# Eight joint transfers of x and Q, halo rows in column tiles, and distances ahead of P

## The chip, the cores and the metric

The kernel runs on the 8 cores of one Trainium2 chip. Each core computes 128 of the 1024 tokens, with no exchange between cores. The metric is the device time of the slowest core, in microseconds.

## What is computed

One layer of a hybrid encoder, in float32, of 1024 tokens and 1024 channels:

```python
h = rms_norm(x, norm1_g)
u, q, k, v = split(h @ w_in)              # 512 | 512 | 128 | 128 columns
a = pool_mixer(u, pool_w, pool_scale)     # trailing means over 2, 4, 8, 16 tokens minus u, a map per group of 128
b = swa_sink_attention(q, k, v, ...)      # 8 query heads, 2 key heads, chunks of 64, window of 128, ALiBi, sinks
x = x + concat(a, b) @ w_out
h2 = rms_norm(x, norm2_g)
x = x + square(relu(h2 @ w_up)) @ w_down  # 4096 hidden columns
```

A core needs, beside its own 128 tokens, the 64 before them for keys and values (KEYS = 192 token columns), and of these the last 15 for the pooling means (HALO = 16).

## The kernel before, in words

**Weights** come in pieces (`PIECES`), each one DMA by SyncE in a written order: Q (4, each joined with a quarter of x in one transfer, `lead`), K (4 of 512 words a partition, for keys and values), P (4 of 1024, for u), O (4 of 2048, w_out), then U and D pieces of the MLP (2048 words, 1 MB). A ring of 8 raw slots holds them. Slots 0 to 2 are first taken by K and P, and the MLP's pieces wait for `w_used`, TensorE's count of pieces it is done with.

**Splits.** TensorE multiplies most weights in three passes of a rounded part and its rest. ScalarE makes the rounded part (`high_part`, L357, and `half_high`, L364, for the two O pieces that are done in halves). DVE subtracts it (`low_part`, L537, `half_low`, L543) and writes the rest over the raw words, in the same slot. x is split in the same way (`x_high`, `x_low`). The function `passes` (L752 to L754) issues the three matmuls. Q alone is multiplied from raw words by plain float32 matmuls, which the profile shows as two records each (L798).

**Front.** For each of four leads ScalarE squares x (L374), DVE multiplies it by the norm's gain (L551), both split it. DVE adds the squares, joins them to one slice (L562), and `sum_squares` (L980) sums over channels on TensorE. Then come K/V, and u for the own rows (`project_u`) and for the halo rows (`project_u_halo`, L788 and L789): x_halo holds the last 16 of the previous 64 tokens, rounded part and rest side by side in 128 columns otherwise zero, so that two matmuls a k-slice do.

**Order.** Each engine runs its queue in the order written by hand. On TensorE: Q, sum_squares, K/V, u(0), halo(0), q transposes, u(1), k transposes, halo(1), bias, scores, u(2), u(3), halo(2), probability transposes and pooling with halo(3) between, `pool_halo`, attend, mix, and the four O pieces. The queries' and keys' inverse roots (`inverse_root`, L321) run on GpSimd, and behind the keys' one GpSimd builds the band matrices of the pooling (L330 to L341) from a row of rates. The distances of ALiBi, the rates, the halo's band and the pooling map lie in one table, `tables`, sent ahead of the last P piece. ScalarE multiplies the distances by the slopes (`scale_distances`, L386).

## Time and profile before

| | |
|---|---|
| median of 3 runs | 152.59 us (152.34 to 152.69) |
| the profiled execution | 152.4 us, its span 150.7 us |
| spans of the 8 cores | 149.1 to 150.7 us |
| TensorE busy | 140.6 us (93%) |
| DVE, ScalarE, GpSimd busy | 114.1, 108.5, 14.2 us |
| the 16 DMA engines | 45.46 MB, 302 GB/s over the span |
| chain that ended last | TensorE 78%, DMA 7%, DVE 6%, ScalarE 4% |

A profile shows one execution on the slowest core. Each row of a timeline gives start, length, engine, line and operation, what is written and read, how many were merged, and in brackets how long the engine idled before and what ended that. PE is TensorE's matmuls, PEld its weight loads, ACT ScalarE, DVE VectorE, POOL GpSimd, SP SyncE. The share of busy time is an average over stages with different limits, so the front (to 50 us) and the MLP have to be read apart.

### The profile page before, as it was taken

The page shows a single profiled execution, that of the slowest core. Times are in us where ns is not written, and L with a number is a line of the kernel's source. Part 1 is how long each engine was busy: PE and PEld are TensorE (multiplying, and loading weights), DVE is VectorE, ACT ScalarE, POOL GpSimd, SP SyncE. Part 2 cuts the span into 40 slices and gives each one's busy share as a digit, 9 for nine tenths or more (in the row PEclk, how much of TensorE's full clock was granted, in tenths as well). Part 3 has the DMA queues.
Part 4 walks back from the last instruction along what each step waited for, and adds up shares of the span by engine and source line. Part 5 has one row for each costly group of instructions (what it writes and reads, how often), then busy time and mean ns, then how long its engine had stood idle before and what let it go on. Part 6 is the DMA issues. An engine that isn't in the chain of part 4 may idle for free.

```text
span 150.7 us, 2193 instructions; the slowest of 8 cores (149.1 to 150.7 us)
## 1 busy us (share of the span) xinstructions
PE 140.6 (93%) x668; PEld 109.4 (73%) x668; DVE 114.1 (76%) x116; ACT 108.5 (72%) x134; POOL 14.2 (9%) x29
## 2 busy tenths in 40 slices
PE   5479999999899899999999999999999999999992
PEld 1033499777676677888888888888888888888892
DVE  0047689458568979999989959959959777974971
ACT  3053697849979997969998697697689669666700
POOL 6000060782000000400000000000000000000000
PEclk9978999999999999999999999999999999999999
DMA  3999999999999999999999999999999999987003
GB/s 92 228 309 292 340 356 327 346 348 325 347 348 344 346 331 348 354 330 333 294 322 311 335 335 357 341 339 333 359 339 346 348 333 348 338 251 233 24 14 125
DMA packets 8218, 45.46 MB, mean 302 GB/s; under 512 B 912, under 2 KB 1168, under 8 KB 4112
## 3 DMA queue, kind: packets, MB, share of 16 engines
q1 hardware_dynamic: 8208, 45.34, 90.1%
q8 instruction: 5, 0.08, 0.2%
q14 instruction: 5, 0.04, 0.1%
HBM read 44.81 MB, written 0.52 MB: 301 GB/s over the span
## 4 chain that ended last, share of the span: by engine, by line
PE 78%; DMA 7%; DVE 6%; ACT 4%; issue 3%; SPq 1%; DVEq 0%; ACTq 0%
PE bank L752 23%; PE bank L754 23%; PE bank L753 22%; DMA lead_s<-lead 7%; PE bank L936 2%; DVE low L537 2%; ACT high L357 1%; DVE s_max L623 1%; PE bank L789 1%; PE bank L788 1%; PE bank L823 1%; DVE x_gain L551 1%; PE bank L843 1%; PE bank L857 1%; ACT x_hi L369 1%
## 5 line engine op out<-in xcount | busy, mean ns | idle before, releaser
L537 DVE TENSOR_TENSOR low<-raw,high 128x2048 fp32r<-128x2048 f32 (+2 forms) x46 | 84.5, 1870 | 11.7 <-ACT high L357 11.5
L357 ACT ACTIVATE high<-raw 128x2048 fp32r<-128x2048 f32 (+2 forms) x46 | 70.9, 1577 | 5.7 <-DMA raw<-w 5.5
L752 PE MATMUL bank<-high,x1T_hi 128*128 128x512 f32 x64 | 25.9, 405 | 0.1
L752 PE MATMUL bank<-high,hT_hi 128*128 128x512 f32 (+1 forms) x68 | 25.7, 378 | 0.0
L754 PE MATMUL bank<-high,hT_lo 128*128 128x512 f32 (+1 forms) x68 | 25.6, 377 | 0.0
L753 PE MATMUL bank<-low,hT_hi 128*128 128x512 f32 (+1 forms) x68 | 25.6, 376 | 0.0
L754 PE MATMUL bank<-high,x1T_lo 128*128 128x512 f32 x64 | 25.0, 391 | 0.0
L753 PE MATMUL bank<-low,x1T_hi 128*128 128x512 f32 x64 | 24.9, 389 | 0.0
L752 PEld LDWEIGHTS bank<-high,hT_hi 128*128 128x128 f32 x68 | 12.8, 188 | 2.3
L753 PEld LDWEIGHTS bank<-low,hT_hi 128*128 128x128 f32 x68 | 12.8, 188 | 2.3
L754 PEld LDWEIGHTS bank<-high,hT_lo 128*128 128x128 f32 x68 | 12.8, 188 | 2.4
L752 PEld LDWEIGHTS bank<-high,x1T_hi 128*128 128x128 f32 x64 | 12.0, 188 | 3.1 <-issue 0.9
L754 PEld LDWEIGHTS bank<-high,x1T_lo 128*128 128x128 f32 x64 | 12.0, 188 | 2.7
L753 PEld LDWEIGHTS bank<-low,x1T_hi 128*128 128x128 f32 x64 | 12.1, 188 | 2.2
L798 PE MATMUL bank<-lead_s,x_gain 128*128 128x512 f32 x16 | 8.9, 718 | 3.3 <-DVE x_gain L551 3.3
L466 ACT ACTIVATE relu<-bank,rinv 128x512 f32<-128x512 f32 x8 | 5.5, 688 | 6.1 <-PE bank L754 6.1
L798 PEld LDWEIGHTS bank<-lead_s,x_gain 128*128 128x128 f32 x16 | 3.4, 223 | 8.9 <-issue 8.9
L476 ACT ACTIVATE hT_hi<-bank 128x512 fp32r<-128x512 f32 x8 | 4.7, 593 | 5.2 <-PE bank L936 5.2
L752 PE MATMUL bank<-high,x_hi 128*128 128x256 f32 (+1 forms) x24 | 8.0, 334 | 0.2 <-issue 0.2
L374 ACT ACTIVATE x_sq<-lead_s 128x384 f32<-128x384 f32 x4 | 2.1, 523 | 7.9 <-DMA lead_s<-lead 7.9
L753 PE MATMUL bank<-low,x_hi 128*128 128x256 f32 (+1 forms) x24 | 7.6, 319 | 0.0
L754 PE MATMUL bank<-high,x_lo 128*128 128x256 f32 (+1 forms) x24 | 7.6, 318 | 0.0
(117 smaller groups left out, 161.3 us busy)
## 6 DMA issues: line engine op xcount, KB each, us to landing
raw<-w SPq DMA_DIRECT2D x32, 1024.0 KB, 11.4
raw<-w SPq DMA_DIRECT2D x12, 512.0 KB, 9.9
lead_s<-lead SPq DMA_DIRECT2D x3, 704.0 KB, 10.6
raw<-w SPq DMA_DIRECT2D x4, 256.0 KB, 13.6
lead_s<-lead SPq DMA_DIRECT2D x1, 721.0 KB, 6.6
x_tok<-x SPq DMA_DIRECT2D x1, 512.0 KB, 26.4
tables_s<-tables SPq DMA_DIRECT2D x1, 480.0 KB, 16.6
y<-x SPq DMA_DIRECT2D x1, 256.0 KB, 2.1
```

Source lines behind the costliest of these rows:

```text
L357: nc.scalar.activation(hi_of(i), raw_of(i), ACT.Copy).then_inc(w_hi, 1)
L369: nc.scalar.activation(x_hi[:, ks, :], x_gain[:, ks, :], ACT.Copy).then_inc(x_hi_ready, 1)
L374: nc.scalar.activation(x_sq[:, ks, :], xT[j], ACT.Square).then_inc(x_sq_ready, 1)
L466: nc.scalar.activation(relu[fb % 2], bank[Z_B[fb % 3]], ACT.Relu, scale=rinv2).then_inc(relu_ready, 1)
L476: nc.scalar.activation(hT_hi[fb % 3], bank[HT_B[fb % 3]].rearrange("p (f n) -> p f n", f=4), ACT.Copy).then_inc(hT_hi_ready, 1)
L537: nc.vector.tensor_tensor(out=lo_of(i), in0=raw_of(i), in1=hi_of(i).bitcast(F32), op=ALU.subtract).then_inc(w_lo, 1)
L551: nc.vector.tensor_tensor(out=x_gain[:, ks, :], in0=xT[j], in1=gain, op=ALU.mult).then_inc(x_gained, 1)
L752: nc.tensor.matmul(out, a_hi, b_hi, start=first, stop=False)
L753: nc.tensor.matmul(out, a_hi, b_lo, start=False, stop=False)
L754: return nc.tensor.matmul(out, a_lo, b_hi, start=False, stop=last)
L798: last = nc.tensor.matmul(bank[Q_B], x_gain[:, k, own], raw_of(i)[:, half_cols(n)], start=k == 0, stop=k == KT - 1)
L936: last = nc.tensor.transpose(bank[HT_B[fb % 3]][:, f * P:(f + 1) * P], hid[fb % 2][:, f * P:(f + 1) * P], ident)
```

## The change

- x and Q come in eight joint transfers, one for each slice of 128 channels. Piece numbers behind Q grow by four: K is 8 to 11, P 12 to 15, O 16 to 19, the MLP from 20.
- Gains and squares are done for each transfer, the splits and the sums of squares still for two slices at once.
- The halo rows of u are computed from raw P words and unsplit x, by four-pass float32 matmuls with 32 tokens as columns (NEAR = 32). Four k-slices go to the four column tiles of a bank, each with its own partial sum, and a second group of four adds the other slices. `pool_halo` sums the four partial results, as its band is repeated four times. x_halo is gone. `sum_squares` writes the scale of the halo rows four times.
- As raw P words must stay, the low parts of P go to slots 6 and 7; pieces 19 and 20, which use these, wait for the near groups.
- Distances and rates are a transfer of their own, `early`, ahead of P. The rest of the tables comes behind P.
- On GpSimd four band copies and a select come ahead of the keys' inverse root. u_own is copied by DVE.
- The queues are written in another order, mix before attend among it.

```diff
-PIECES = [("Q", j, 0, 2 * BANK) for j in range(4)]
+PIECES = [("Q", k, 0, BANK) for k in range(KT)]
...
-LEADS = 4
-X_WORDS = 2 * KEYS
-WHOLE = {AT["Q", j, 0] for j in range(4)}
+LEADS = KT
+X_WORDS = KEYS
+WHOLE = {AT["Q", k, 0] for k in range(KT)}
...
+    return X_WORDS + BANK + (0 if j else N_COLS)
...
+NEAR = 32
+E_DIST, E_RATE, EARLY_WORDS = 0, 2 * P, 3 * P
+T_HALO, T_MAP = 0, GROUPS * HALO
...
     n = RING_START + i - FRONT - slots
     if n < 0:
-        return None
+        return {-2: AT["P", 1, 0], -1: AT["P", 3, 0]}.get(n) if slots == RAW else None
     return (AT["K", 3, 0], AT["P", 1, 0], AT["P", 3, 0])[n] if n < RING_START else i - slots
...
+        P_LOW = {AT["P", j, 0]: (RAW - 2 + j // 2, j % 2 * 2 * BANK) for j in range(4)}
+        def lo_of(i):
+            if i in P_LOW:
+                slot, at_word = P_LOW[i]
+                return low[slot][:, at_word:at_word + width(i)]
+            return in_slot(low, i)
...
             for j in range(LEADS):
                 sp.dma_start(lead[j], lead_d[j]).then_inc(lead_in[j], 16)
-            for i in range(LEADS, FRONT - 1):
+            for i in range(LEADS, FRONT):
+                if i == AT["P", 0, 0]:
+                    sp.dma_start(early, early_d).then_inc(early_in, 16)
                 load_piece(i)
             sp.dma_start(tables, tables_d).then_inc(tables_in, 16)
-            for i in range(FRONT - 1, FIRST_MLP):
+            for i in range(FRONT, FIRST_MLP):
...
             def inverse_root(var, out, n, var_sem, out_sem):
...
-            inverse_root(k_var, k_r, 4, k_var_ready, k_r_ready)
-            pool.wait_ge(tables_in, 16)
+            pool.wait_ge(early_in, 16)
             for g, w in enumerate(WINDOWS):
                 nc.gpsimd.tensor_scalar(out=band[:, g, :], in0=rate, scalar1=1.0 / w, scalar2=None,
                                         op0=ALU.max).then_inc(band_steps, 1)
             pool.wait_ge(band_steps, GROUPS)
             nc.gpsimd.affine_select(out=band, in_=band, compare_op=ALU.is_ge, fill=0.0, base=0,
                                     pattern=[[0, GROUPS], [1, P]], channel_multiplier=-1).then_inc(band_steps, 1)
+            inverse_root(k_var, k_r, 4, k_var_ready, k_r_ready)
             pool.wait_ge(band_steps, GROUPS + 1)
...
-            def halo_high():
-                sc.wait_ge(halo_zero, 1)
-                nc.scalar.activation(x_halo[:, :, CHUNK - HALO:CHUNK], x_gain[:, :, CHUNK - HALO:CHUNK],
-                                     ACT.Copy).then_inc(halo_hi_ready, 1)
...
             def scale_distances(s):
-                sc.wait_ge(tables_in, 16)
+                sc.wait_ge(early_in, 16)
...
             for j in range(LEADS):
                 square_x(j)
-                x_high(j)
-            high_part(4)
-            high_part(5)
-            high_part(6)
+                if j % 2:
+                    x_high(j // 2)
+            high_part(8)
             square_q()
-            high_part(7)
-            halo_high()
-            high_part(8)
             high_part(9)
             high_part(10)
-            square_k()
-            copy_values()
+            high_part(11)
             scale_distances(0)
             scale_distances(1)
+            high_part(12)
+            high_part(13)
+            square_k()
+            high_part(14)
+            copy_values()
+            high_part(15)
             copy_qT()
-            high_part(11)
             copy_kT()
-            half_high(12, 0)
             exponentials(0)
-            copy_u_own()
+            half_high(16, 0)
             exponentials(1)
-            half_high(12, 1)
+            copy_u_halo()
             copy_pT(0)
-            copy_u_halo()
+            half_high(16, 1)
             copy_pT(1)
-            half_high(13, 0)
             copy_pooled()
+            half_high(17, 0)
             b_high()
             a_high()
-            half_high(13, 1)
-            high_part(14)
-            high_part(15)
-            high_part(16)
-            high_part(17)
+            half_high(17, 1)
             high_part(18)
+            high_part(19)
+            high_part(20)
+            high_part(21)
             x1T_high(0)
-            high_part(19)
...
+                nc.vector.tensor_scalar(out=x_gain[:, j, :], in0=xT[j], scalar1=cols[:, C_G1 + j:C_G1 + j + 1],
+                                        scalar2=None, op0=ALU.mult).then_inc(x_gained, 1)
...
-            def halo_low():
-                dve.wait_ge(halo_hi_ready, 1)
-                near = slice(CHUNK - HALO, CHUNK)
-                nc.vector.tensor_tensor(out=x_halo[:, :, 2 * CHUNK - HALO:2 * CHUNK], in0=x_gain[:, :, near],
-                                        in1=x_halo[:, :, near].bitcast(F32), op=ALU.subtract).then_inc(halo_lo_ready, 1)
...
+            def copy_u_own():
+                dve.wait_ge(u_own_done, 1)
+                dve.wait_ge(rinv1_ready, 1)
+                nc.vector.tensor_scalar(out=u_own, in0=bank[U_B], scalar1=rinv1[:, 1:2], scalar2=None,
+                                        op0=ALU.mult).then_inc(u_copied, 1)
...
-            gain_x(0)
-            x_low(0)
-            gain_x(1)
-            x_low(1)
-            add_squares(1)
-            gain_x(2)
-            x_low(2)
-            add_squares(2)
-            gain_x(3)
+            for j in range(LEADS):
+                gain_x(j)
+                if j in (3, 5, 7):
+                    x_low(j // 2 - 1)
+                if j in (4, 6):
+                    add_squares(j // 2 - 1)
             x_low(3)
             add_squares(3)
             join_squares()
-            low_part(4)
-            low_part(5)
+            low_part(8)
             input_variance()
+            low_part(9)
             query_sums()
-            low_part(6)
-            low_part(7)
-            halo_low()
-            low_part(8)
+            low_part(10)
+            low_part(11)
+            low_part(12)
             query_norm()
-            low_part(9)
-            low_part(10)
+            low_part(13)
             key_sums()
+            low_part(14)
             key_norm()
-            low_part(11)
+            low_part(15)
             softmax_head(0)
             softmax_head(1)
+            copy_u_own()
             softmax_tail(0)
-            half_low(12, 0)
+            half_low(16, 0)
             softmax_tail(1)
-            half_low(12, 1)
-            half_low(13, 0)
+            half_low(16, 1)
+            half_low(17, 0)
             b_low()
             a_low()
-            half_low(13, 1)
-            low_part(14)
-            low_part(15)
+            half_low(17, 1)
+            low_part(18)
+            low_part(19)
             add_x1(0)
-            low_part(16)
+            low_part(20)
             x1T_low(0)
             add_x1(1)
-            low_part(17)
-            low_part(18)
+            low_part(21)
+            low_part(22)
             x1T_low(1)
...
-            def project_u_halo(j):
-                hi, lo = blocks(AT["P", j, 0], BANK)
-                pe.wait_ge(halo_lo_ready, 1)
-                for n in range(2):
-                    k = 2 * j + n
-                    nc.tensor.matmul(bank[UH_B], x_halo[:, k, :], hi[:, n, :], start=k == 0, stop=False)
-                    last = nc.tensor.matmul(bank[UH_B], x_halo[:, k, :], lo[:, n, :], start=False, stop=k == KT - 1)
-                last.then_inc(w_used, 1)
+            def project_u_near(r):
+                near = slice(CHUNK - NEAR, CHUNK)
+                for g in range(4):
+                    k = 4 * r + g
+                    i = AT["P", k // 2, 0]
+                    landed(pe, i)
+                    last = nc.tensor.matmul(bank[UH_B][g * NEAR:(g + 1) * NEAR, :], x_gain[:, k, near],
+                                            raw_of(i)[:, half_cols(k % 2)], start=r == 0, stop=r == 1)
+                last.then_inc(w_used, 2)
             def project_q(j):
                 i = AT["Q", j, 0]
                 landed(pe, i)
                 pe.wait_ge(x_gained, j + 1)
-                for n in range(2):
-                    k = 2 * j + n
-                    last = nc.tensor.matmul(bank[Q_B], x_gain[:, k, own], raw_of(i)[:, half_cols(n)],
-                                            start=k == 0, stop=k == KT - 1)
-                last.then_inc(w_used, 1)
+                nc.tensor.matmul(bank[Q_B], x_gain[:, j, own], raw_of(i), start=j == 0,
+                                 stop=j == KT - 1).then_inc(w_used, 1)
...
             def sum_squares():
                 pe.wait_ge(x_sq_sum, 4)
-                before = slice(0, CHUNK)
-                for rows, c, tokens in ((slice(0, P), 0, slice(0, P)), (slice(0, P), 1, own),
-                                        (slice(0, CHUNK), 2, before), (slice(CHUNK, P), 2, before)):
+                near = slice(CHUNK - NEAR, CHUNK)
+                for rows, c, tokens in [(slice(0, P), 0, slice(0, P)), (slice(0, P), 1, own)] + [
+                        (slice(g * NEAR, (g + 1) * NEAR), 2, near) for g in range(4)]:
...
-            for j in range(4):
-                project_q(j)
+            for k in range(KT):
+                project_q(k)
             sum_squares()
             for j in range(4):
                 project_kv(j)
             project_u(0)
-            project_u_halo(0)
+            project_u(1)
             transpose_q()
-            project_u(1)
+            project_u_near(0)
             transpose_k()
-            project_u_halo(1)
+            project_u(2)
             score_bias()
             score()
-            project_u(2)
             project_u(3)
-            project_u_halo(2)
+            project_u_near(1)
+            pool_own()
             transpose_probs(0)
-            pool_own()
-            project_u_halo(3)
+            pool_halo()
             transpose_probs(1)
-            pool_halo()
+            mix()
             attend()
-            mix()
```

The host function lays out the inputs to match: eight slices of x, `early` and the shorter `tables`, the halo's band repeated four times.

## Rows read from the trace of the kernel before

**Rows 1.** The cores: span and mean granted TensorE clock.

```profile
core 5: 150.7 us, clock 0.989
```

**Rows 2.** Stages: length, busy us (instructions) by engine, granted clock, DMA share, GB/s.

```profile
90.00:120.00 30.00, 30.00 (x140) 24.85 (x139) 25.58 (x14) 23.84 (x19) 0.00 (x0) 1.00 1.00 343
```

**Rows 3.** Waits of TensorE up to 60 us: for what, us, times, longest.

```profile
PE bank L752 <- DVE low L537: 0.9, 1, 0.9
```

**Rows 4.** The chain that ended last: start, length, what.

```profile
43.60 0.63 ACT abT_hi L430 x2
...
47.08 2.30 DVE low L537
```

**Rows 5.** Timelines of DVE and ScalarE late in the MLP: start, length, instruction, idle before.

```profile
126.51 2.29 DVE L537 TENSOR_TENSOR low<-raw,high 128x2048 fp32r<-128x2048 f32 x1 [1.03 <-ACT high L357]
...
131.18 0.69 ACT L466 ACTIVATE relu<-bank,rinv 128x512 f32<-128x512 f32 x1 [1.35 <-PE bank L754]
```

**Rows 6.** Timeline behind the last x transfer.

```profile
14.83 0.55 DVE L551 TENSOR_TENSOR x_gain<-lead_s 128x384 f32<-128x384 f32 x1
...
17.23 0.36 DVE L562 TENSOR_TENSOR x_sq<-x_sq 128x192 f32<-128x192 f32 x1
...
17.74 0.79 PE L980 MATMUL bank<-ones,x_sq 128*128 128x1 f32 x8 [0.26 <-DVE x_sq L562]
...
18.46 0.39 PE L752 MATMUL bank<-high,x_hi 128*128 128x256 f32 x1
```

**Rows 7.** First use of x; landing of the first and last K piece.

```profile
7.70 0.52 ACT L374 ACTIVATE x_sq<-lead_s 128x384 f32<-128x384 f32 x1 [4.54 <-DMA lead_s<-lead]
...
raw<-w SPq DMA_DIRECT2D x1, 256.0 KB, 12.5
...
raw<-w SPq DMA_DIRECT2D x1, 256.0 KB, 13.6
```

**Rows 8.** Timeline of TensorE on core 0: Q, halo, transposes, attend, mix.

```profile
13.35 1.96 PE L798 MATMUL bank<-lead_s,x_gain 128*128 128x512 f32 x4 [0.29 <-DVE x_gain L551]
...
25.74 0.39 PE L788 MATMUL bank<-high,x_halo 128*128 128x512 f32 x1
...
26.65 0.60 PE L812 MATMUL bank<-ident,q_n 128*128 128x128 f32 x4
...
40.43 1.08 PE L873 MATMUL bank<-probs_T,values 128*64 128x256 f32 x8
...
41.45 1.16 PE L857 MATMUL bank<-pooled_T,tables_s 128*128 128x128 f32 x8
```

**Rows 9.** Timelines of core 5, K/V to the scores.

```profile
21.71 0.19 PEld L752 LDWEIGHTS bank<-high,x_hi 128*128 128x128 f32 x1 [0.34 <-issue]
...
25.77 1.72 ACT L386 ACTIVATE bias<-tables_s,lead_s 128x256 bf16<-128x256 f32 x4
...
30.80 1.16 PE L823 MATMUL bank<-k_T,q_T 64*128 64x128 f32 x16
```

**Rows 10.** Timelines of GpSimd on core 5, then of GpSimd and DVE on core 0.

```profile
27.27 1.01 POOL L321 TENSOR_TENSOR k_r<-k_var,minus_half 128x4 f32<-128x4 f32 x1 [4.33 <-DVE k_var L591]
...
28.26 2.81 POOL L330 TENSOR_SCALAR band<-tables_s 128x128 f32<-128x128 f32 x4
...
31.21 0.64 POOL L333 TENSOR_SCALAR_AFFINE_SELECT band<-band 128x512 f32<-128x512 f32 x1
...
27.37 2.12 POOL L330 TENSOR_SCALAR band<-tables_s 128x128 f32<-128x128 f32 x4
...
29.62 1.24 POOL L333 TENSOR_SCALAR_AFFINE_SELECT band<-band 128x512 f32<-128x512 f32 x1
...
29.13 1.23 DVE L537 TENSOR_TENSOR low<-raw,high 128x1024 fp32r<-128x1024 f32 x1 [1.09 <-ACT high L357]
```

**Rows 11.** Core 5: the first Q matmul, and the clock after it.

```profile
8.57 8.91 PE L798 MATMUL bank<-lead_s,x_gain 128*128 128x512 f32 x16 [3.27 <-DVE x_gain L551]
...
9.00:10.00 1.00, 1.00 (x3) 0.40 (x2) 0.56 (x1) 0.04 (x1) 0.00 (x0) 0.54 0.91 332
```

More of the change, by code:

```diff
@@ L150, in build_program @@
         at[0] = max(end, at[0])
-        x_halo = place("x_halo", [P, KT, 2 * CHUNK], F32R)
         lead[0] = place("lead0_s", [P, lead_words(0)])
-        cols = lead[0][:, X_WORDS + 2 * BANK:X_WORDS + 2 * BANK + N_COLS]
-        xT = [t[:, 0:X_WORDS].rearrange("p (k n) -> p k n", k=2) for t in lead]
+        cols = lead[0][:, X_WORDS + BANK:X_WORDS + BANK + N_COLS]
+        xT = [t[:, 0:X_WORDS] for t in lead]
         x_tok = place("x_tok", [TOK, D])
@@ L316, in _ @@
             nc.gpsimd.tensor_copy(out=ident_short, in_=ident).then_inc(pool_set, 1)
-            nc.gpsimd.memset(x_halo.bitcast(F32), 0.0).then_inc(halo_zero, 1)
             def inverse_root(var, out, n, var_sem, out_sem):
@@ L404, in square_q @@
             def square_q():
[L405 removed]
+                sc.wait_ge(w_used, done("Q", KT - 1, 0))
                 nc.scalar.activation(q_sq, bank[Q_B], ACT.Square).then_inc(q_sq_ready, 1)
@@ L1051, in lay_weights @@
         out.append(piece.transpose(1, 0, 2).reshape(-1))
-    return np.concatenate(out), [q_w[2 * j:2 * j + 2].transpose(1, 0, 2).reshape(P, 2 * BANK) for j in range(LEADS)]
+    return np.concatenate(out), list(q_w)
 def shape_tables():
@@ L1088 @@
         first = min(c, 1)
[L1089 removed]
+        slices = mine.T.reshape(KT, P, KEYS)
         leads = {f"lead{j}": np.ascontiguousarray(np.concatenate(
[L1091 to L1093 removed]
+            [slices[j], q_pieces[j]] + ([] if j else [cols]), axis=1)) for j in range(LEADS)}
+        early = np.concatenate([dist[first].reshape(P, 2 * P), np.broadcast_to(rate[first], (P, TOK))], axis=1)
+        tables = np.concatenate([halo[first].reshape(P, GROUPS * HALO),
                                  pool_w.transpose(1, 0, 2).reshape(P, GROUPS * P)], axis=1)
```

50 lines of the change are left out of this document (19 added, 31 removed).

## Prediction

> **What bounds the kernel now.** I read the cores first: core 5 ends last, at 150.7 us [rows 1]. The program's time of this execution is 152.4 us, so 1.7 us lie around the span. Then the stages: between 90 and 120 us TensorE is busy all 30 us at full clock while the DMA engines' share is 1.00 [rows 2], so in the MLP all that TensorE starts later ends later. TensorE's waits up to 60 us hold only one of weight behind its first data, 0.9 us for a `low` part [rows 3]. The chain of waits says which: `abT_hi` copies at 43.6, `high` copies behind them on ScalarE, and at 47.08 the 2.3 us `low` of the third w_out piece [rows 4]. I take **the start of that `low`** as the clock of this kernel: what moves it moves the end.
>
> DMA stands just behind. Late in the MLP a `low` that had waited for its `high` starts at 126.51 and ends at 128.8; TensorE needs it when the U piece before it is done, which is when `relu` starts, 131.18 [rows 5]. So a front that is more than some 2.3 us earlier gains no more; a later front is not hidden by anything.
>
> **Part by part, on core 5.**
>
> 1) *Eight joint transfers.* The same bytes, each transfer half as long. The last lands where it did, just before the last gain starts (14.83), if a transfer costs nothing of itself. Behind it stood, in order, the gain (0.55), x_hi, x_lo, the squares' sum, the join (17.23), sum_squares on TensorE (17.74) and K/V (18.46) [rows 6]. The last gain falls from 384 words to 192; the join, of 192, takes 0.36, so it is some 0.25 us shorter. sum_squares grows from 8 records in 0.79 us to 12: +0.35. Sum +0.1: K/V starts at 18.5 to 18.6. The Q matmuls end some 1.4 us earlier, as one is left behind the last transfer and not two, but the squares set K/V's start, not Q. A transfer's own cost, from both sides: from the first lead (7.70) to the last gain are 7.1 us for three leads of 0.72 MB, 6.3 us at the 343 GB/s of rows 2, so at most 0.26 us each and 1.0 for four more; nothing below zero, since the bytes are the same. The K pieces, 0.26 MB each, are nearest in size: issued at 3.5 and 5.4, the first and the last land 12.5 and 13.6 us later, all four within 3 us [rows 7]. I take 0 and keep 1.0.
>
> By the Trainium skill (DMA: Bandwidth & Descriptors, Anatomy of one DMA) each transfer carries a fixed cost of some 2 us; paid one after the other, four more would put the time at 160. The K pieces show that here such a cost lies side by side.
>
> 2) *Halo rows in column tiles.* Removed: 16 matmuls of 512 columns, four for each P part, 0.91 us a part (25.74 to 26.65), 3.64 us together; off the path also x_halo's memset, copy and subtraction. Added: two groups of four four-pass matmuls of 512 columns. Alone, two such matmuls (four records of Q) take 1.96 us and start 0.86 us apart, so a group written one behind the other is 3.4 us. The nearest row is attend: four four-pass matmuls of 256 columns, 0.43 each and 1.7 in series, take 1.02 us on two column tiles (40.43 to 41.45) [rows 8]. So two tiles do run together. I take 1.05 us for a group; the ends are 0.86 and 3.4, with 1.75 if only two tiles run together.
>
> 3) *Order on TensorE.* From K/V to the scores came u0, halo, q transposes, u1, k transposes, halo, bias. Now come u0, u1, q, near, k, u2, bias. Two halo parts (1.82) go, one u part (six matmuls at 0.23, as the halo's four in 0.91: 1.38) and one near group (1.05) come: **+0.61 us**. K/V loses its wait of 0.34 at 21.71 (`low` 6 now comes in time, as the first `low`s need not wait for K/V's start): **-0.34**. Scores began at 30.80 [rows 9]. The other two halo parts stood behind the scores, where near's second group stands now; that frees 0.8 us of TensorE and shortens nothing, for TensorE waits there for the softmax.
>
> 4) *Distances and rates first.* 0.2 MB goes ahead of P, 0.3 MB less ahead of its last part: P's first three parts land 0.6 us later, the last 0.9 earlier. ScalarE's bias copies (1.72 us) [rows 9] go ahead of P's `high` copies. u1 now wants its `low` 1.4 us after K/V's end with no halo part between: a wait of 0 to 0.35. **+0.1**.
>
> 5) *The key's inverse root on GpSimd.* Before, `k_r` ran at 27.27 for 1.01 us with DVE idle, and the band came behind it. Now five of the band's instructions come before, and a `low` of 1.21 us is issued between k_var and k_norm, so it starts just as `k_r` wants to. The rows on GpSimd show what that does. Four band copies take 2.12 us on core 0 and 2.81 on core 5, where a `low` falls among them; the big select takes 0.64 on core 5 and 1.24 on core 0, where a `low` (29.13 to 30.36) is under way when it starts at 29.62 [rows 10]. A GpSimd step that meets a running `low` is held for what is left of it. Walked without that, `k_r` ends near 27.95 and k_n at 28.55, ahead of TensorE at 28.9. Held by one `low`, k_n is at 29.5 (+0.7); with the select held too, 30.2 (+1.3). The k transposes stand ahead of u2, scores and all behind on TensorE, so this is paid in full. Ends 0 and 1.3, I take **+0.7**, as all nine steps around it lie among `low`s.
>
> The Trainium skill states this rule (SBUF — State Buffer, Who interferes with whom): a VectorE instruction with two inputs in SBUF and a GpSimd instruction that reads SBUF keep each other out, whoever comes first. It speaks against this change; without it the time would be 0.7 us less. The trace agrees, 1.24 us against 0.64.
>
> 6) *Behind the scores.* u_own's copy goes from ScalarE to DVE, between the softmax heads and tails; a half `high` takes its place on ScalarE and is a little longer; the halo copy comes ahead of the first probabilities' copy. Mix goes ahead of attend: it now waits for two copies on ScalarE (1.2), and b_hi is no longer covered by mix (0.6), while a_hi no longer waits for it. With the rows' durations the walk gives 15.1 us from the scores' end to the first 2048-word `low`; before, 47.08 - 31.96 = 15.12 [rows 4, 9]. So 0, ends -0.4 and +0.6. ScalarE now also takes x1T's first half ahead of piece 22; that spares DVE a wait but TensorE none, as it has no wait behind the third w_out piece [rows 3].
>
> 7) *Low P parts in other slots.* On SyncE piece 19, and x_tok behind it, now wait for the first near group (29 us), and piece 20 for the second (34.5). The DMA queue then still holds 7 and 6 us of work, so it costs nothing, also with a near group of 3.4 us.
>
> Sum: +0.1 + 0.61 - 0.34 + 0.1 + 0.7 + 0 = **+1.2 us** on core 5. Core 0 has no wait of 0.34 to lose but gets its transfers a little earlier, and ends where 5 does or before. Arrival differs from run to run and by core, so I take 0.9 for the slowest: 152.4 + 0.9 = **153.3 us**. The median of the runs shown is 0.2 above the profiled run; the step from before to after is what I forecast.
>
> **Rivals.**
> A) *Faster.* `k_r` starts before the `low` (no 0.7), u1 does not wait, a group takes 0.9, the softmax stage has its 0.4: +0.1 + 0.46 - 0.34 - 0.4 = -0.2, and with transfers landing 0.5 us earlier, since each of DMA's engines finishes its small share sooner, 151.7. It turns on `k_r` alone: once that is held for over 0.7 us, this is no longer faster. Rows 10 speak against it.
> B) *Tiles in twos or singly.* +0.7 or +2.35: 154.0 or 155.6. Attend speaks for two, no row for four.
> C) *A transfer costs 0.26 us.* +1.0: 154.3. For it: the leads' 7.1 us; against: the K pieces.
> D) *Half clock.* TensorE ran at 0.54 of its clock at 9 to 10 us after idling for 3.27 us up to 8.57 [rows 11]. It will now idle between Q's matmuls and behind the scores. Three such us of low clock on the path cost 1.5 more: 154.8.
> E) *All hidden.* `k_r` and P's lateness find slack: +0.3 and less, 152.6.
>
> **Chances.** The forecast's case (+0.4 to +1.4) 0.37, A 0.25, B 0.10, C 0.06, D 0.05, E 0.17. A measurement of this kernel can tell 0.2%, some 0.3 us. Faster 0.25 (A), same 0.20 (E and the low end of the forecast's case), slower 0.55. The range, 151.7 to 154.9, takes in A's end, C, D and two tiles; single tiles and a front still earlier are left out.
>
> **What would show it.** On the slowest core: K/V's first matmul at 18.3 to 18.7; near groups of 1.0 to 1.2 us; `k_r` over 1.01 us long and TensorE waiting 0.4 us or more at the k transposes; scores at 31.3 to 32.2; the first 2048-word `low` at 47.5 to 48.5; no wait of TensorE in the MLP. If the scores begin before 30.8, (3) or (5) is wrong; if that `low` starts less than 14.8 us behind the scores' end, (6); if TensorE waits in the MLP, (7).

## Result, and the profile after

The changed kernel takes 155.85 us (median of 4 runs: 155.36, 155.42, 156.29 and 170.44), the kernel before 152.64 beside it. The ratio is 1.0197, with a 95% interval of 1.0143 to 1.0251: slower for certain, but whether by more than 2% is open. In some executions of either kernel (here the one of 170.44 us) the cores of a die are granted a lower clock throughout; no ratio below counts them, and for norm, late_own, best and best_nofill, whose chip showed no others, only stages at full clock are compared. Forecast were 153.3 us and a range up to 154.9, so the sign was right and the size was not. The profiled execution took 156.29 us. The cores of it (span, mean granted clock), to set against [rows 1]:

```profile
core 1: 154.4 us, clock 0.967
core 2: 153.3 us, clock 0.978
core 3: 151.5 us, clock 1.000
core 4: 154.2 us, clock 0.967
core 5: 152.5 us, clock 0.989
core 7: 154.6 us, clock 0.967
```

Before, seven of eight cores showed 0.999 or 1.000, and the longest span was 150.7. Now only core 3 does, and it is the shortest. So I read core 3 for what the change does at full clock, and core 7, which ends last, for the rest. All starts are in us; "before" is core 3 too:

| start of | before | core 3 | core 7 | core 4 |
|---|---|---|---|---|
| last x_sq | 14.33 | 14.86 | 14.45 | 14.39 |
| K/V | 18.46 | 18.25 | 17.85 | 17.79 |
| k transposes | 28.45 | 29.36 | 28.97 | 29.78 |
| scores | 30.14 | 31.53 | 31.15 | 31.99 |
| first transposes of probabilities | 35.56 | 37.28 | 36.90 | 37.75 |
| output projection | 42.45 | 44.66 | 46.08 | 46.50 |
| first 2048-word `low` | 46.68 | 48.30 | 49.71 | 49.98 |
| end (span) | 150.6 | 151.5 | 154.6 | 154.2 |

Core 3 ends 0.9 us later than before, which is the size that was forecast, though for the slowest core. Core 7 has the same scores and then loses 1.8 us up to that `low`, and 1.7 more behind it. Core 4 loses 1.5 us already at K/V.

Core 7, TensorE's waits between 31 and 47 us (for what, us, times, longest); core 3 has the same four:

```profile
PE bank L850 <- ACT pooled_T L424: 1.3, 1, 1.3
PE bank L836 <- DVE u_own L615: 1.0, 1, 1.0
PE bank L878 <- ACT abT_hi L449: 1.0, 1, 1.0
PE bank L843 <- ACT u_halo L420: 0.8, 1, 0.8
```

These are 4.1 us of idle time. Before, core 0 (and core 3) had 1.0 us there:

```profile
PE bank L850 <- ACT u_halo L420: 0.6, 1, 0.6
PE bank L864 <- DVE scores L642: 0.4, 1, 0.4
```

So the waits for u_own, pooled_T and abT_hi are new, 3.3 us together. Core 7 in stages, columns as in [rows 2], and its mix and attend, to set against [rows 8]:

```profile
28.00:37.00 9.00, 7.01 (x53) 4.61 (x50) 5.61 (x15) 4.00 (x18) 3.86 (x9) 1.00 0.99 338
37.00:41.00 4.00, 2.02 (x17) 1.57 (x15) 3.16 (x6) 3.57 (x10) 0.00 (x0) 0.95 1.04 353
41.00:50.00 9.00, 7.88 (x25) 5.69 (x26) 4.47 (x8) 5.74 (x10) 0.00 (x0) 0.50 0.99 326
50.00:52.00 2.00, 2.00 (x8) 1.59 (x7) 2.00 (x2) 2.00 (x2) 0.00 (x0) 0.79 0.25 82
52.00:54.00 2.00, 2.00 (x10) 1.60 (x10) 2.00 (x1) 2.00 (x2) 0.00 (x0) 1.00 0.33 37
```

```profile
41.17 2.04 PE L850 MATMUL bank<-pooled_T,tables_s 128*128 128x128 f32 x8 [1.33 <-ACT pooled_T L424]
43.15 1.98 PE L866 MATMUL bank<-probs_T,values 128*64 128x256 f32 x8
46.08 0.77 PE L878 MATMUL bank<-high,abT_hi 128*128 128x512 f32 x1 [0.95 <-ACT abT_hi L449]
```

TensorE was busy 2.02 us of 4 (37 to 41), and then (41 to 50) ran nine us at 0.50, that is at 1.2 and not 2.4 GHz. Mix takes 2.04 us for 1.16, attend 1.98 for 1.08. Behind it the DMA engines nearly stand still: they are busy 0.25 and 0.33 of their time where [rows 2] has 1.00. SyncE was waiting for the end of the first output projection before it could issue the next piece. With the half clock this projection starts 1.4 us later than on core 3 and ends 3.6 us later, at 51.3 and not at 47.7. Its last four matmuls, core 7 and then core 3, and core 7's wait of the DMA queue (the other groups are left out):

```profile
49.63 1.66 PE L882 MATMUL bank<-high,abT_lo 128*128 128x512 f32 x4
...
46.58 1.07 PE L882 MATMUL bank<-high,abT_lo 128*128 128x512 f32 x4
```

```profile
SPq L297 <- PE bank L882: 14.2, 1, 14.2
```

On core 3 that wait is 10.0 us, and between 50 and 54 us no microsecond has a DMA share under 0.73. The hole comes back at the end: `low` to end is 104.9 us on cores 1 and 7, where the share of 50 to 54 us is 0.37 and 0.29, and 104.2 on core 4, where it is 0.81. It is 103.2 to 103.5 on the five others.

K/V on core 2, three stages, and the Q matmuls ahead of it:

```profile
13.00:17.00 4.00, 2.63 (x7) 0.66 (x5) 3.08 (x8) 2.48 (x6) 0.00 (x0) 1.00 1.01 320
17.00:22.00 5.00, 5.00 (x35) 4.97 (x36) 3.85 (x9) 4.21 (x9) 3.43 (x3) 0.66 1.00 326
22.00:24.00 2.00, 2.00 (x19) 2.00 (x18) 2.00 (x3) 0.98 (x1) 2.00 (x3) 1.00 1.00 339
```

```profile
9.17 1.10 PE L792 MATMUL bank<-lead_s,x_gain 128*128 128x512 f32 x2 [0.56 <-DVE x_gain L548]
...
16.97 0.75 PE L973 MATMUL bank<-ones,x_sq 128*128 128x1 f32 x12 [1.11 <-DVE x_sq L560]
```

TensorE now waits ahead of single Q matmuls and 1.11 us ahead of sum_squares. On cores 2 and 4 K/V then runs at 0.66 in its first 5 us and takes 7.32 us, not 5.85. Counted by stretches of 1 us under 0.95: there is half clock at K/V on 2 cores and behind the scores on 6; core 5 has it at 13 to 17 us, which costs K/V 0.5. Before, it stood on one core only, at Q [rows 11].

### The profile page after: what moved, and what is told of

Read it like the earlier page. It is cut to its first block, busy times and chain, and to the rows that moved or that the text cites. A ratio compares the mean times of both kernels' runs of the same rounds, so it can differ in the third digit from the quotient of the medians.

```text
span 154.2 us, 2231 instructions; the slowest of 8 cores (151.5 to 154.6 us)
## 1 busy us (share of the span) xinstructions
PE 141.4 (92%) x671; PEld 109.0 (71%) x672; DVE 114.4 (74%) x120; ACT 108.0 (70%) x136; POOL 16.1 (10%) x28
## 4 chain that ended last, share of the span: by engine, by line
PE 79%; DMA 6%; ACT 4%; issue 3%; DVE 2%; SPq 2%; POOL 1%; DVEq 0%; ACTq 0%; POOLq 0%
PE bank L746 23%; PE bank L748 23%; PE bank L747 23%; DMA lead_s<-lead 6%; PE bank L929 2%; SPq L301 2%; ACT scores L436 2%; POOL k_r L331 1%; PE bank L878 1%; PE bank L866 1%; PE bank L879 1%; PE bank L850 1%; PE bank L816 1%; PE bank L843 1%; PE bank L882 1%
## 5 line engine op out<-in xcount | busy, mean ns | idle before, releaser
L792 PE MATMUL bank<-lead_s,x_gain 128*128 128x512 f32 x16 | 8.4, 626 | 2.4 <-DVE x_gain L548 2.3
L746 PE MATMUL bank<-high,x_hi 128*128 128x256 f32 (+1 forms) x24 | 8.6, 358 | 0.0
L747 PE MATMUL bank<-low,x_hi 128*128 128x256 f32 (+1 forms) x24 | 8.4, 350 | 0.0
L748 PE MATMUL bank<-high,x_lo 128*128 128x256 f32 (+1 forms) x24 | 8.4, 349 | 0.0
L792 PEld LDWEIGHTS bank<-lead_s,x_gain 128*128 128x128 f32 x16 | 2.4, 188 | 8.4 <-issue 8.4
L383 ACT ACTIVATE x_sq<-lead_s 128x192 f32<-128x192 f32 x8 | 2.9, 364 | 7.0 <-DMA lead_s<-lead 6.9
```

The source lines that it names most:

```text
L383: nc.scalar.activation(x_sq[:, j, :], xT[j], ACT.Square).then_inc(x_sq_ready, 1)
L746: nc.tensor.matmul(out, a_hi, b_hi, start=first, stop=False)
L747: nc.tensor.matmul(out, a_hi, b_lo, start=False, stop=False)
L748: return nc.tensor.matmul(out, a_lo, b_hi, start=False, stop=last)
L792: nc.tensor.matmul(bank[Q_B], x_gain[:, j, own], raw_of(i), start=j == 0, stop=j == KT - 1).then_inc(w_used, 1)
```

## Experiments

**The changed kernel once more.**

> The changed kernel once more, beside the experiments on the same chip. Both theories: 155 to 156.5 us, 2.5 to 3.5 over the kernel before. The clock theory (TensorE falls to half clock behind the scores since it idles there) expects most cores at a mean clock of 0.96 to 0.99, and any core at 1.000 to have a span of some 151.5 us.

It took 156.58 us beside 152.49 before. Its profile, of another execution (157.94 us), has half clock at K/V on four cores and behind the scores on six. The places are the same, which cores they take is not. Core 2 again has the waits and the full clock, and a span of 152.4 us.

Theory: the idle time, not the work, costs the 3 us, by way of TensorE's clock. Rivals: the order of the copies itself (waits that are paid in full), the eight transfers, or GpSimd's late `k_r`. "fill" below is bf16 matmuls of 512 columns on data of no meaning, into a bank that is written anew behind them; the outputs stay the reference's.

**Idle time filled behind the scores.**

```diff
+            fill(PT_B[0], 4)
             pool_own()
...
+            fill(PT_B[1], 3)
             pool_halo()
...
+            fill(MIX_B, 5)
             mix()
...
+            fill(POOLED_B, 4)
             project_out(1, 0)
```

> The changed kernel with 16 bf16 matmuls of 512 columns (0.21 us each, results overwritten) in the four waits of TensorE behind the scores: 4 ahead of the own pooling, 3 ahead of the halo pooling, 5 ahead of mix, 4 ahead of the output projection. Clock theory: no half clock between 38 and 52 us, no drained DMA queue at 50 to 54 us, all cores at 151 to 152 us, time 153.2 us (-2.6). Rival (order of the queues and GpSimd's held root alone make the loss): 155.8 us or more, as work is only added.

154.42 us, ratio 1.0131 (1.0081 to 1.0182): 16 matmuls more and, by the ratios, 1.0 us less than the changed kernel. The two intervals overlap, and 153.2 was expected, so the total alone shows little; the stages do. No core has half clock behind the scores, and `low` starts 16.77 us behind the scores' start on all eight (as on core 3 above). What is left is K/V: cores 0, 3 and 7 have half clock there and end at 152.7 to 153.3, the five others at 151.1 to 151.8. Core 1, where every wait has shrunk to what the fill left of it:

```profile
39.57 1.24 PE L979 MATMUL bank<-load 128*128 128x512 bf16 x5
41.06 1.13 PE L850 MATMUL bank<-pooled_T,tables_s 128*128 128x128 f32 x8 [0.25 <-ACT pooled_T L424]
42.12 1.08 PE L866 MATMUL bank<-probs_T,values 128*64 128x256 f32 x8
```

The copies end when they ended: the mix starts 10.03 us behind the scores with and without the fill. So the 1.2 to 1.8 us there are the clock and nothing else. The five cores without any half clock end at 151.8 us at the latest, 1.1 later than the slowest core before (150.7). The changed kernel's slowest core ends 3.9 us later than that one, so roughly 2.8 us go with the clock.

**Less work behind the scores of the kernel before.** Halo parts 2 and 3 are cut to 32 columns, so the halo rows of the output are incomplete.

```diff
+                    c = BANK if j < 2 else 32
-                    nc.tensor.matmul(bank[UH_B], x_halo[:, k, :], hi[:, n, :], start=k == 0, stop=False)
+                    nc.tensor.matmul(bank[UH_B][:, 0:c], x_halo[:, k, :], hi[:, n, 0:c], start=k == 0, stop=False)
```

> The kernel before with the third and fourth halo part cut from 512 columns to 32, 0.8 us less work each for TensorE behind the scores; the halo rows of u are then wrong beyond column 32. Nothing on the path is longer. Clock theory: TensorE idles about 1.6 us more between 34 and 40 us, so some cores fall to half clock there and the kernel becomes slower, 153.5 to 155.5 us. Rival (idle time does not matter, only order and waits): 152.3 to 152.7 us.

152.26 us, ratio 0.998 (0.9959 to 1.0002), and no half clock behind the scores (two cores have it at Q): the slowdown that the theory expected did not come. TensorE's wait for the scores' copy grows from 0.4 to 1.0 us on core 0, the one for u_halo shrinks from 0.6 to 0.2, and the clock holds:

```profile
PE bank L865 <- DVE scores L642: 1.0, 1, 1.0
PE bank L851 <- ACT u_halo L420: 0.2, 1, 0.2
```

So most of the work that was cut did not become idle time, and scores to `low` got shorter by 0.5 us (16.0 for 16.5). Less halo work alone does not let the clock fall. The changed kernel has 4.1 us of waits here, and fill shows that they matter.

**Every early gap filled.** Besides, one such matmul behind each Q matmul and four ahead of sum_squares.

> The kernel of fill with 12 more such matmuls in the Q stage: one behind each Q matmul, four ahead of the sums of squares, where TensorE waits 1.1 us. Clock theory, second place: the half clock at 17 to 22 us, which three of eight cores of fill still showed and which makes K/V 7.3 us long and not 5.85, goes as well; every core at 151.0 to 151.8 us, time 152.7 to 153.2 us (fill was 154.4). Rival (that half clock does not come from TensorE's idling): again some cores with K/V of 7.3 us, 154.4 us.

No core has half clock anywhere. It takes 155.57 us on a chip where the kernel before took 154.93: ratio 1.0039 (1.0001 to 1.0078), where 1.0197 was measured on the first chip. That would put 1.6 of the 2.0% down to the clock. But the kernel before is 2.3 us slower on this chip, for a reason that no profile here shows, so the share is only a rough one. The rest is work and waits at full clock: K/V to `low` 29.8 to 30.3 us against 28.2 before.

**The key's inverse root ahead of the band.** One line moved on GpSimd; no fill in `kroot`, all fills in `fill_all_kroot`.

> The changed kernel with the keys' inverse root ahead of the band's instructions on GpSimd, as before. Theory of the held root: the root starts 1.4 to 1.7 us earlier but still meets a low part; the keys are ready before TensorE wants them, its wait of 0.9 us at the k transposes goes, scores 0.7 to 0.9 us earlier, time -0.8 us (155.1) as the half clock stays. Rival (the root is not what TensorE waits for; scale or values are): no change, 155.9.

Half clock at K/V on 4 cores, behind the scores on 6; 156.67 us, ratio 1.0258 (1.0211 to 1.0304), no better, where 155.1 was expected. But TensorE's wait at the k transposes went from 0.9 to 0.3 us on core 1. From u0 to the k transposes it is 4.66 us on all cores, where the changed kernel has 5.0 to 5.4 on six cores (4.7 on the two with half clock at K/V). Part of it comes back at once: from scores to the transposes of probabilities it is 6.1 us, not 5.76, as was expected of the band's last steps, which now fall into the softmax.

> The kernel of fill_all with the keys' root ahead of the band on GpSimd. Held-root theory: the wait at the k transposes goes (0.5 us on cores at full clock), but kroot showed the stage from scores to the first probability transposes 0.3 us longer, as the band's steps now run on to meet DVE in the softmax. So scores -0.5, first 2048-word low -0.2, time -0.2 us. Rival (no give-back): -0.5 us.

1.0023 (0.9996 to 1.0050), not to be told from fill_all's ratio. K/V to `low` is 29.6 to 29.7 us on six cores and at most 30.0, where fill_all has 29.8 to 30.3.

**`k_norm` ahead of `low_part(14)` on VectorE** (and all fills). This run and the second one below (late_own) went to a chip where the kernel before took 162.13 us. There I read the stages of cores 0 and 1, which had full clock up to 58 us.

> The changed kernel with dummy matmuls in every early gap of TensorE (the version of fill_all), and on VectorE key_norm issued ahead of low_part(14) instead of behind it; GpSimd's order is untouched. Theory (while VectorE writes its 2048-word low part, GpSimd's select takes 1.68 us where the others beside idle time of VectorE take 0.5 to 0.7, so k_r comes late): the select before k_r falls to 0.6 to 0.9 us, k_r and k_n come 0.5 to 0.9 us earlier, TensorE's wait of 0.9 us at the transposes of k_n becomes 0 to 0.4, scores start 0.4 to 0.8 us earlier on every core, and the total is 0.3 to 0.8 us under that of the filled version (ratio to the kernel before 0.998 to 1.002). Rival (the select is long for another reason, or the wait is for the chain on GpSimd itself): the select keeps 1.4 us or more, the wait stays, no gain.

It takes 164.62 us. The wait for k_n is gone, and a wait for the `low` that was moved back stands 1 us later. K/V to `low` is 29.9 us on core 0, as in fill_all. Core 0:

```profile
28.34 1.07 PE L784 MATMUL bank<-raw,x_gain 128*32 128x512 f32 x8
29.34 0.44 PE L798 MATMUL bank<-ident,k_n 128*128 128x128 f32 x2
30.39 0.47 PE L746 MATMUL bank<-high,x_hi 128*128 128x512 f32 x1 [0.62 <-DVE low L536]
```

**`project_u(2)` behind the scores,** and then the copy of u_own behind the first softmax tail.

> The kernel of fill_all with the third u part behind the scores instead of ahead of them, as before. Order theory: scores 1.4 us earlier than in fill_all, on a core at full clock at 30.0 instead of 31.4; the u part falls in a wait of TensorE; first 2048-word low 1.4 us earlier, time -1.3 us (151.6). Rival (DVE and ScalarE, not the scores, set the stage behind them): less than half of it.

Ratio 1.0061 (1.0034 to 1.0088), where 1.3 us less than fill_all was expected. The scores start 1.05 us sooner behind the k transposes (1.12 for 2.17), and the probabilities 1.05 later behind them (6.8 for 5.75): the copy of u_own stands in VectorE's queue ahead of the softmax tail and waits for `project_u(3)`, which is later now. K/V to `low` is 29.3 to 29.9 us, some 0.5 less than in fill_all, and the total has nothing of it.

> The filled version with project_u(2) behind the scores (the version of fill_all_late), and besides VectorE's copy u_own is issued behind its first softmax tail, and the transposes of the first probabilities ahead of the own tokens' pooling. Theory (in fill_all_late the softmax of head 0 waited behind u_own in VectorE's order, so the 1.0 us gained ahead of the scores was given back): from the scores to the first transposes of the probabilities 5.7 to 5.9 us instead of 6.8, the first 2048-word low part 0.6 to 1.0 us earlier than in fill_all_late, ratio to the kernel before 0.997 to 1.002. Rival (the length behind the scores is not set there): 6.5 us or more remain, or the gain is lost at the mix; ratio 1.004 to 1.008.

It takes 163.51 us beside 162.13 before. From scores to these transposes it is 5.92 us again on cores 0 and 1, as the theory has it. But the mix then comes 4.8 us behind them and not 3.9, so K/V to `low` is 29.4 and 29.7 us, as in fill_all_late. The wait is only handed on from stage to stage.

**Four transfers.** x and Q as in the kernel before, the rest as changed.

> The changed kernel with x and Q in four joint transfers again, gains and squares two slices at once as before, everything else as changed. Theory: the last lead lands 0.5 us earlier; Q's last four records end later, so TensorE is busy up to the squares; no half clock in K/V (K/V 5.85 us on all cores), K/V starts within 0.2 us of the changed kernel's. The half clock behind the scores stays (5 of 8 cores), so the time is 154.5 to 155.8 us. Rival (eight transfers cost nothing): no difference, with half clock in K/V on some cores.

158.02 us on fill_all's chip (154.93 before), ratio 1.0161 (1.0088 to 1.0233); 154.5 to 155.8 was expected without regard to the chip. No core has half clock at K/V. Four have it at Q, from 8 to 13, one of them up to 16. Four have it behind the scores, and these end at 152.5 to 156.5 us, the others at 151.5 to 152.4. So it is the eight transfers that open the gaps which cost K/V its clock, and the two places are independent.

**Attend ahead of mix,** alone.

> The changed kernel with attend issued ahead of mix, as before, and nothing else; no dummy matmul. Theory (the half clock comes from TensorE's four waits for small copies, 4.1 us in all, and the mix is the one that waits 1.3 us for pooled_T): the wait at the mix falls to 0.3 us or less, since attend's 1.06 us lie in it, and the clock stays up behind the scores on 4 or more of 8 cores; scores to first low part 16.5 to 16.8 us there; the stretches at half clock at K and V stay; ratio 1.008 to 1.018. Rival (the waits for u_own and u_halo ahead of it are enough): half clock behind the scores on 6 or more cores, ratio 1.018 to 1.025.

155.20 us, 1.0145 (1.0102 to 1.0189), inside the theory's interval but for another reason. There is half clock behind the scores on all 8 cores, only shorter: `low` starts 16.9 to 17.6 us behind the scores where it was 18.0 to 18.6. The mix's wait goes, and so does the one for abT_hi; one of 0.8 for probs_T comes. The rival is right about the clock, though not about its ratio of 1.018 or more: the waits for u_own and u_halo with this one, 2.6 us in all, are enough.

**Most orders undone, column tiles, eight transfers and the early distances kept.** The key's root ahead of the band, `k_norm` ahead of `low_part(14)`, u_own on ScalarE behind the first exponentials with the other copies and halves there as before, 17 matmuls of fill (8 and 4 in the Q stage, 2 and 3 behind the scores; left out here), and on TensorE

```diff
-            project_u_near(0)
             transpose_k()
-            project_u(2)
+            project_u_near(0)
             score_bias()
             score()
+            project_u(2)
...
+            transpose_probs(0)
             pool_own()
-            transpose_probs(0)
-            pool_halo()
             transpose_probs(1)
-            mix()
+            pool_halo()
             attend()
+            mix()
```

> The changed kernel's eight transfers and column tiles, with the old order elsewhere: the inverse root of k ahead of the band on GpSimd, key_norm ahead of low_part(14), u_own back on ScalarE, transposes of k ahead of the near group, project_u(2) behind the scores, attend ahead of the mix; 1 dummy matmul behind each Q matmul, 4 ahead of sum_squares, 2 and 3 behind the scores. Theory (what costs is the idle time of TensorE with the half clock that follows, and the waits for k_n and for u_own): no stretch at half clock on any core, scores 0.3 to 0.6 us earlier than in the kernel before, scores to first low part as before (16.5 us), ratio to the kernel before 0.995 to 0.998. Rival (the transfers or the halo tiles themselves cost): ratio 1.002 or more.

161.82 us on the chip of norm, where the kernel before took 162.13; K/V to `low` is 27.58 us on cores 0 and 1. So it was run on another chip.

> The kernel of best once more, on another chip. Theory (column tiles and eight transfers gain when no wait for u_own and k_n is added): from the start of K and V to the first 2048-word low part 27.6 us on every core, against 28.2 before, no half clock, ratio 0.994 to 0.998. Rival (what is gained there is given back later, or by a later landing of x): ratio 0.999 to 1.004.

K/V to `low` is 27.6 us on six cores (28.0 on the two others), 0.6 less than before, at full clock: expected and found. But it takes 153.60 us, 1.0051 (1.0024 to 1.0078), above both intervals that were named. The 0.6 us and more are lost in the MLP: `low` to end is 103.5 to 106.7, before 103.6 to 104.3. Core 0, waits of TensorE behind 46 us, and DVE late in the MLP, to set against [rows 3, 5]:

```profile
PE bank L744 <- DVE low L541: 2.7, 5, 0.9
```

```profile
129.41 2.29 DVE L541 TENSOR_TENSOR low<-raw,high 128x2048 fp32r<-128x2048 f32 x1 [1.22 <-ACT high L367]
```

The `high` ahead of it waited for the piece to land:

```profile
127.39 1.92 ACT L367 ACTIVATE high<-raw 128x2048 fp32r<-128x2048 f32 x1 [1.59 <-DMA raw<-w]
```

The DMA share is 1.00 from 18 to 120 us, as before, so this front has met the stream of weights.

> The kernel of best_nofill once more, with no dummy matmul. Theory: half clock at K and V on 1 to 4 cores (1.5 us each), behind the scores on none or one, so the slowest core is 1.0 to 1.5 us later than with dummies, ratio 1.000 to 1.008. Rival: no core at half clock, ratio as in best2.

Without the 17 matmuls of fill: 1.0066 (1.0035 to 1.0098), not to be told from best2. There is half clock at K/V on 2 cores and behind the scores on none, where TensorE's waits are 0.8 us in all. On norm's chip this kernel (best_nofill) took 162.86 us.

**And four transfers again.**

> The kernel of best_nofill (column tiles, old order elsewhere, no dummy matmul) with four joint transfers of x and Q as in the kernel before. Theory (eight transfers land later by 0.5 us and set all weights behind them back by as much; they also make TensorE idle between Q's matmuls, hence the half clock at K and V): last x_sq starts 0.3 to 0.6 us earlier than in best_nofill3, 5 to 12 GB/s more in the first 18 us, no half clock at K and V, from K/V to the first 2048-word low part 27.5 to 28.0 us, TensorE's waits for low parts in the MLP 1.0 us or less, ratio 0.995 to 0.999. Rival (the stream of weights bounds the MLP whatever the transfers are, so a shorter front gains nothing): the waits in the MLP are 1.5 us or more, ratio 1.000 to 1.005.

> The kernel of best_nofill2 on the chip of best_four. Theory: ratio 1.003 to 1.010 as before, half clock at K and V on 1 to 4 cores, above best_four by 0.5 to 1.5 us. Rival: within 0.3 us of best_four.

Four transfers: 152.95 us, 1.0010 (0.9993 to 1.0028). No core has half clock behind Q; two have it at Q, from 8 to 12 us. Eight on the same chip: half clock at K/V on five cores, 1.0007 (0.9985 to 1.0029). By the totals the two can't be told apart, where the theory expected 0.5 to 1.5 us between them. K/V to `low` is 28.0 us, inside its expectation, and still the kernel is not faster than before.

> The kernel of best_four with 5 dummy matmuls in the two waits behind the scores. Theory: as best_four within 0.2 us, since the idle time left behind the scores is short enough for the clock. Rival: best_four shows half clock behind the scores and this kernel does not, and it is 0.5 us or more faster.

With five matmuls of fill: 152.25 us, 0.9982 (0.9964 to 1.0001), 0.7 us under best_four, though that had no half clock behind the scores in its profile. So neither its theory (within 0.2 us) nor its rival (half clock in best_four) holds. Why, the profiles don't show: K/V to `low` is 28.0 in both, and best_four's one long core waits 2.7 us for `low`s in the MLP. The best version found is level with the kernel before, at most 0.4% faster.

What eight transfers do is plain in ScalarE's last squares on core 1, first with eight (the kernel of best_nofill2 on best_four's chip), then best_four:

```profile
13.10 0.36 ACT L383 ACTIVATE x_sq<-lead_s 128x192 f32<-128x192 f32 x1 [0.38 <-DMA lead_s<-lead]
14.66 0.36 ACT L383 ACTIVATE x_sq<-lead_s 128x192 f32<-128x192 f32 x1 [1.20 <-DMA lead_s<-lead]
```

```profile
13.45 0.52 ACT L384 ACTIVATE x_sq<-lead_s 128x384 f32<-128x384 f32 x1 [1.09 <-DMA lead_s<-lead]
```

In the kernel before, best_four and best_four_fill alike, four cores move 267 to 272 GB/s in the first 18 us and start the last square at 13.4 to 13.8; the other four move 243 to 255 and start it at 14.3 to 15.0. With eight transfers (the changed kernel, att, best2, best_nofill2) all cores are of the second kind: 246 to 256 GB/s, 14.3 or later. Which cores are early is not random. In all five profiles with four transfers (these three, nocover, and four, on a chip where all cores are later) it is one of each pair, 0 and 1, 2 and 3, 4 and 5, 6 and 7: it moves 14 to 25 GB/s more than its neighbour and starts the last square earlier. With eight transfers two neighbours differ by 10 GB/s at most.

## Why the forecast missed

Step 6 failed, and step 1 in the same way: both let TensorE idle more and priced that idle time by its length or at nothing. The half clock behind it cost 1.2 to 1.8 us behind the scores on six cores and 1.5 us in K/V on two, and on three cores a hole in the stream of weights behind it.

**(1) Eight transfers:** K/V's start was to be +0.1 and was -0.2 on core 3, +0.1 in the mean of the cores; the last square is 0.5 us later, the chain behind it takes 3.40 us for 3.64 to 4.13, where the forecast had it 0.1 longer. The price of a transfer, taken as 0 with an upper end of 0.26 each, is an estimated 0.14 (the mean over the cores of the last x_sq is 0.57 later, for four more). That is right in the sum by luck, as both terms were wrong and cancel. The step did say that Q ends earlier and that the squares set K/V's start. It did not ask what the gaps between Q's matmuls do to the clock in K/V.

**(2) Column tiles:** 1.05 was taken for a group. Core 7:

```profile
33.83 1.06 PE L784 MATMUL bank<-raw,x_gain 128*32 128x512 f32 x8
```

Four tiles run together; rival B fell.

**(3) to (5),** K/V to scores: on a core without the 0.34 to lose, 0.61 + 0.1 + 0.7 = +1.41; core 3 shows 13.28 for 11.68, +1.60. The wait for k_n is 0.95 of it, and the one for `low` that had been put at 0.1 did not come. `k_r` (core 7, GpSimd, then DVE), to set against [rows 10]:

```profile
25.49 1.68 POOL L342 TENSOR_SCALAR_AFFINE_SELECT band<-band 128x512 f32<-128x512 f32 x1
27.14 1.03 POOL L331 TENSOR_TENSOR k_r<-k_var,minus_half 128x4 f32<-128x4 f32 x1
```

```profile
25.44 1.23 DVE L536 TENSOR_TENSOR low<-raw,high 128x1024 fp32r<-128x1024 f32 x1
28.34 0.49 DVE L593 TENSOR_TENSOR k_n<-bank,k_r 128x128 f32<-128x128 f32 x2 [1.68 <-POOL k_r L331]
```

The select, 0.64 alone, starts 0.05 us behind a `low` of 1.23 and takes 1.68: the hold of step 5, on this core in the select and not in `k_r`. On core 0 it is `k_r` that takes 1.87. On core 0 of fill_all the select comes 0.02 us first and takes 0.64, the `low` beside it 1.70 and the `k_r` behind it 2.00. The Trainium skill (SBUF — State Buffer, Who interferes with whom) has a VectorE instruction with two inputs in SBUF and a GpSimd instruction that reads SBUF block each other, the first one winning, and these rows agree. The +0.7 stood. It was not worth 0.7 to the kernel, though: kroot and norm took the wait away, and more or less of it went to the softmax or to the next `low`.

**(6) Behind the scores,** where the forecast failed. Its walk gave 15.1 us from the scores' end to the `low`; core 3 has 15.6, inside its ends, and +0.23 on its own before. What failed is that the walk gave the new waits by name (1.2 and 0.6), priced each only by its own length, and closed with "So 0, ends -0.4 and +0.6". **Idle time of TensorE was given no price beyond its length, and it had one of 1.2 to 1.8 us.** Step 3's sentence that freeing TensorE there "shortens nothing" is a smaller miss: nocover cuts twice that work and gains 0.5 us of scores to `low`. Rival D named the mechanism and both places, at 0.05; it was there on 7 of 8 cores. The row for it [rows 11] had an idle of 3.27 us ahead; I took that as a condition, though the four waits behind the scores together are 4.1 us. D's size, 1.5 for one place, was right (K/V +1.5, scores +1.2 to +1.8). What decides between two cores with the same waits stays open: core 3 has all four without half clock, and the stages whose waits behind the scores sum to 0.8 to 1.2 us (before, nocover, best_nofill2) never fell in their profiles.

**(7) Slots:** "The DMA queue then still holds 7 and 6 us of work" was for pieces 19 and 20, and there is no hole there. But the piece behind the output projection has no such cover: with the half clock its wait is 14.2 us for 10.0 and opens a hole of 3 us in DMA. On the three cores with a hole `low` to end is 0.7 to 1.7 us longer than on the others; that the hole is the reason is read from this order of sizes, no run closed it alone. Step 7 was right at full clock alone.

**The slack in the MLP.** I read off a margin of 2.3 us. best2's front is 0.6 us shorter and finds `low`s late on 5 of 8 cores: the margin of one core and one piece was taken for that of all. It bears on rival A, whose 151.7 was not to be had. On core 3 the one wait of [rows 3] fell from 0.90 to 0.44 us; with 0.3 more that I can't place, `low` to end is 0.7 shorter, which the forecast did not have, and +0.9 came out through +1.60 + 0.23 - 0.21 - 0.72. That core 3 shows the forecast's figure is luck in part: the forecast's 1.2, less 0.3 for the arrival, had other terms.

**C** (a transfer costs 0.26) fell as priced, and with it the 160 us of fixed costs paid one after the other. **E** and **A** fell with (5).

## What to carry to other kernels

Price every new wait of TensorE twice: by its length, and by what the work behind it would cost at half clock. Look at the waits of a stage together and not one by one: here 2.6 and 4.1 us in three or four pieces were followed by half clock on eight and six of eight cores. Then ask which transfer waits for that work. Where such waits can't be removed, matmuls without meaning in them cost nothing here and took the half clock away on all eight cores. A copy moved to relieve one engine is worth what the queue it enters can spare, and a step that is moved off the path may only hand its wait to the next one.

## What had not been expected

- 16 dummy matmuls of 512 columns (4.1 us of TensorE's time) make the kernel 1.0 us faster by the ratios, and none of them delays anything.
- The clock can fall for long behind short waits: 1.33 us was the longest in the stage, and nine us at half clock followed.
- Eight smaller transfers move 10 GB/s less in the first 18 us than four (mean of the cores 251 against 261 in the kernel before), at the same busy share (0.87); it is the early cores that lose, one of each pair. What makes one of a pair early with four transfers, and which one, stays open.
- best_four and best_four_fill differ by 0.7 us without a difference in clock behind the scores; this stays open too.
